# Filler matmuls on TensorE in the waits of a decoder layer's router and after its last normalisation

**Profile.** One profiled execution on the slowest core, in us unless ns is written; L12 is line 12 of the kernel. 1 busy time (PEld: TensorE's weight loads), 2 busy tenths in 40 slices (PEclk: granted clock), 3 DMA queues, 4 the chain that ended last, 5 costly groups with the idle time before them and its releaser, 6 DMA issues. The chain is left out here.

```text
span 1740.2 us, 23286 instructions
## 1 busy us (share of the span) xinstructions
PE 1460.3 (84%) x9076; PEld 1197.8 (69%) x9076; DVE 823.7 (47%) x1292; ACT 620.3 (36%) x1132; POOL 210.8 (12%) x200
## 2 busy tenths in 40 slices
PE   5899899899999649997168997989999995699962
PEld 4698555899997547664157985559999975566631
DVE  2133566533334466653722236755333345666537
ACT  2241366422221226653223313653222212266532
POOL 0002000000000331111500110000000014111115
PEclk9999899899999759999579998999999996699985
DMA  6423200322222259973443132002222313599724
GB/s 233 126 68 141 97 2 2 112 83 81 87 73 84 94 229 351 356 294 127 150 150 119 62 142 97 2 30 99 83 82 79 123 42 144 208 349 353 293 97 153
DMA packets 71295, 239.13 MB, mean 137 GB/s; under 512 B 27946, under 2 KB 36024, under 8 KB 61516
## 3 DMA queue, kind: packets, MB, share of 16 engines
q1 hardware_dynamic: 61388, 218.41, 35.5%
q0 software_dynamic: 9792, 19.17, 3.1%
HBM read 224.00 MB, written 34.22 MB: 148 GB/s over the span
## 5 line engine op out<-in xcount | busy, mean ns | idle before, releaser
L1298 PE MATMUL ps<-xT_high,w_high 128*128 128x288 f32 x768 | 230.0, 299 | 15.3 <-DVE w_ring_low L1417 15.3
L1299 PE MATMUL ps<-xT_low,w_high 128*128 128x288 f32 x768 | 228.4, 297 | 0.0
L1300 PE MATMUL ps<-xT_high,w_ring_low 128*128 128x288 f32 x768 | 227.4, 296 | 0.0
L467 PE MATMUL ps<-z_w_high_part,oT_low 128*128 128x454 f32 (+1 forms) x320 | 121.6, 380 | 50.3 <-DVE z_w_ring_low L909 34.8
L1298 PEld LDWEIGHTS ps<-xT_high,w_high 128*128 128x128 f32 x768 | 146.4, 191 | 15.9 <-DVE w_ring_low L1417 15.5
L1300 PEld LDWEIGHTS ps<-xT_high,w_ring_low 128*128 128x128 f32 x768 | 146.9, 191 | 0.0
L1299 PEld LDWEIGHTS ps<-xT_low,w_high 128*128 128x128 f32 x768 | 146.8, 191 | 0.0
L1397 ACT ACTIVATE tanh_gate<-ps 128x576 f32<-128x576 f32 x48 | 31.3, 652 | 304.5 <-PE ps L1300 304.5
L1176 POOL TENSOR_SCALAR ln_rs<-ln_mv 128x1 f32<-128x1 f32 (+1 forms) x20 | 18.2, 912 | 881.1 <-DVE ln_mv L1170 880.8
L909 DVE TENSOR_TENSOR z_w_ring_low<-z_w_ring,z_w_high_part 128x908 fp32r<-128x908 f32 (+1 forms) x40 | 44.1, 1103 | 162.7 <-ACT z_w_high_part L781 162.7
L1669 PE MATMUL ps<-down,hidT 128*128 128x512 f32 x256 | 115.7, 595 | 5.2 <-ACT hidT L1720 2.7
(11 more groups left out here) (329 smaller groups left out, 3310.4 us busy)
## 6 DMA issues: line engine op xcount, KB each, us to landing
gate_up<-in_we SPq DMA_DIRECT2D x32, 2048.0 KB, 10.4
down<-in_we SPq DMA_DIRECT2D x32, 1024.0 KB, 9.0
w_ring<-in_wm SPq DMA_DIRECT2D x32, 640.0 KB, 3.9
z_w_ring<-in_wtm SPq DMA_DIRECT2D x32, 454.0 KB, 3.5
w_ring<-in_wm SPq DMA_DIRECT2D x16, 768.0 KB, 4.3
y_rows<-expert_rows SPq DMA_DIRECT2D x8, 1024.0 KB, 8.4
w<-in_w SPq DMA_DIRECT2D x2, 2048.0 KB, 8.0
sel_pages<-in_sel_pages SPq DMA_DIRECT2D x32, 128.0 KB, 2.0
```

Source lines behind the costliest of these rows:

```text
L467: pe.matmul(out, w[0], x[0], start=first, stop=False)
L1298: pe.matmul(out, w[0], x[0], start=first, stop=False)
L1299: pe.matmul(out, w[0], x[1], start=False, stop=False)
L1300: return pe.matmul(out, w[1], x[0], start=False, stop=last)
```

**Old kernel.**

- median of 3 runs: 1741.65 us (1741.12 to 1746.61)
- the profiled execution's own time: 1742.05 us
- its span, first to last instruction: 1740.2 us
- mean granted TensorE clock: 0.912 of full
- PE busy: 1460.3 us, 84%
- DVE, ACT, POOL busy: 823.7, 620.3, 210.8 us

**Task.**

```python
def trunk_layer(x, pos0, past, lw, w_router, b_router):
    m, st = token_mixers(x, pos0, past, lw)
    x = layer_norm(DN_ALPHA * x + m, lw['ln1_g'], lw['ln1_b'])
    f = moe_ffn(x, w_router, b_router, lw['w_gate'], lw['w_up'], lw['w_down'])
    x = layer_norm(DN_ALPHA * x + f, lw['ln2_g'], lw['ln2_b'])
    return x, st
```

```python
    hg = jnp.einsum('ntd,edf->ntef', h, w_gate)
    hu = jnp.einsum('ntd,edf->ntef', h, w_up)
    act = jax.nn.silu(hg) * hu * combine[..., None].astype(h.dtype)
    return jnp.einsum('ntef,efd->ntd', act, w_down)
```

**Modification.** Two local functions issue fp32 matmuls of constants (`ones` by the first 512 columns of the constants' tile) into a PSUM bank that nothing reads at the time: bank 7 in the first block, bank 0 in the second. Nothing waits for them and they signal nothing. They are in TensorE's queue ahead of its waits: 9 ahead of the wait for the choice, 7 ahead of the wait for the slots, 4 ahead of the wait for the gathered rows; in the second block 20 ahead of the first transposes, 2 after each tile's transposes, and 6 more at the end.

```diff
             @block.tensor
             def _(pe):
 
+                def keep_busy(times):
+
+                    for _ in range(times):
+                        pe.matmul(ps[:, 7, :], c["ones"], k.const[:, 0:512], start=True, stop=True)
+                keep_busy(9)
                 pe.wait_ge(sel_ready, 1)
...
                 last.then_inc(rank_done, 1)
 
+                keep_busy(7)
                 pe.wait_ge(lanes_ready, 1)
...
+                keep_busy(4)
                 pe.wait_ge(x_in[0], 16)
                 rows_t(0)
...
             @block.tensor
             def _(pe):
+                def keep_busy(times):
+
+                    for _ in range(times):
+                        pe.matmul(ps[:, 0, :], k.c["ones"], k.const[:, 0:512], start=True, stop=True)
+                keep_busy(20)
                 for i in range(NTT):
                     norm.transposes(pe, i)
+                    keep_busy(2)
+                keep_busy(6)
```

**Effect.** The edit hardly moved the run time (+0.36%).

The changed kernel took 1749.84 us (median of 10 runs, 1745.45 to 1755.72); the kernel before, timed in the same rounds on the same chip, took 1742.62 us (10 runs, 1740.02 to 1747.41). The ratio is 1.0036, with a 95% interval of 1.0020 to 1.0052: slower by 6.3 us, 3.5 to 9.1 us. (A ratio in this document is not the quotient of the two medians, which would be 1.0041 here; the two can differ a little.) The prediction was a ratio of 1.0025 and 1746 us, with a range of 1738 to 1754. The profiled execution of after took 1750.01 us.

A forecast was written before the change was run, and what follows sets the result against it. PE's clock, halved after idle waits in each layer's router and at its end, was taken as the bound. Router -3.0 and end +5.1 us per layer, +4.2 over two layers, on 1742.05 gave 1746 us, range 1738 to 1754.

The forecast's parts named there:

- The fillers at the layer's end: Behind the last tile: eight fillers end after the last store and delay the block's end, costing 5.1 us per layer.
- Case 4: Layer's end: the fillers there cost nothing, as the barrier counts only issue or another engine holds it; 1736 us, chance 0.12.
- case 5: Router and last block: the fillers never raise the clock; +47 us, 1789 us, chance 0.03.
- case 2: Last block: half clock at the fourth tile, the last eight fillers start cold; +12 us, 1754 us, chance 0.15.
- The ranks and the table: Router, first two waits: faster ranks bring 0, the faster table 0.8 us of 2.4, because DVE's weight splits decide.
- The first chunk: Behind the third wait: transposes gain 0.94 us, first `gate_up` up to 2.5; router taken at 3.0 us per layer.
- case 3: Router: the clock falls again in the third wait and the gain mostly vanishes; +7.8 us, 1750 us, chance 0.15.
- The last block's start: Ahead of the last block's first tile: twenty fillers, 19.9 us, just fit into 19.4 us or a little more.
- What is gained stays: Chunks behind the router: loads wait for PE's progress, so the pipeline moves as a whole and keeps the router's gain.
- Nothing comes back behind it: Next layer's start: all starts later by the tail's delay, some 12 us of idleness remain, so the loss isn't recovered.
- the sum of +4.2 us: Whole kernel: router -3.0 and layer's end +5.1 give +2.1 us per layer, over two layers.
- The likeliest case: Whole kernel: router gain and tail loss as summed, +1.4 to +8 us, 1743 to 1750 us, chance 0.55.

The follow-up runs named there:

- e4: The change with 14 in place of 6 fillers at the end, so 16 behind the last tile; 1765.48 us, ratio 1.0117.
- e5: e1 without the nine fillers ahead of the wait for the choice (7 and 4 stay); 1739.74 us, ratio 0.9970.
- e6: e1 with DVE's four weight splits moved behind the table and five fillers instead of seven in the second wait; 1735.06 us, ratio 0.9939.
- e9: The kernel before, with only DVE's order changed (ranks and table ahead of the weight splits), no fillers; 1745.12 us, ratio 1.0004.
- e1: The change without any filler in the layer's last block; the router's 9, 7 and 4 stay; 1738.11 us, ratio 0.9971.
- e3: The change without the eight fillers behind the last tile; the other last-block and router fillers stay; 1738.96 us, ratio 0.9981.
- e2: The change without the router's 9, 7 and 4 fillers; those of the last block stay; 1753.80 us, ratio 1.0060.
- e8: e1 with five fillers added at the start of each layer's projection, ahead of its first wait; 1738.51 us, ratio 0.9962.

**Why the prediction was right.**

**The fillers at the layer's end** were taken at 5.1 us per layer and measured at 5.09 and 5.10. The working held in its parts. Counted from the issue of the last store, the eight started after 1.08 us (predicted 872.1 - 871.04 = 1.1) and ended after 8.21 us (predicted 879.1 - 871.04 = 8.1). A filler was taken at 0.87 us; e4 gives 0.86. Eight are 6.9 us, so some 1.8 us of them cost nothing: the 1.0 us that PE had in hand, and 0.9 us because the last transposes were done earlier. The ninth to the sixteenth cost all of their 6.87 us. Case 4 is refuted by e4, and case 5 by the clock.

**The cold tail, case 2,** did not come. In after's windows of the last block the clock is mixed while the second tile passes, and full from the third tile on:

```profile
857.20:863.40 6.20, 4.96 (x12) 2.77 (x12) 5.97 (x7) 2.20 (x3) 5.90 (x5) 0.64 0.21 85
863.40:880.00 16.60, 13.32 (x48) 6.55 (x48) 4.42 (x3) 3.91 (x7) 4.37 (x6) 1.00 0.23 79
```

The case was to decide on a clock of 0.50 at the last group's start; it was 1.00. This stretch holds 24 transposes between 24 records of fillers, so it doesn't separate them, and what the Trainium skill says on transposes ("TensorE: Matmul & The Clock Gate", section "Part 4: PE-mode transpose") is neither confirmed nor refuted by it. A cold tail from it would have been worth +12 us, and is not what happened.

**The ranks and the table.** The ranks are worth 0 and the table 0.8 us, because DVE's splits stand in its queue: the table came 0.88 us earlier in both layers, e5 shows the nine fillers to be worth nothing as far as there, and e6 with e9 shows the splits to be the cause. Here the mechanism was right to the last tenth.

**The first chunk.** The router's gain was taken at 3.0 us per layer out of 4.2. Measured are 2.5 and 2.9 us in after's profile, 2.8 and 4.5 in e1's, 3.1 us on the mean of the ten layers with 9, 7 and 4 fillers, and 2.5 us per layer (1.6 to 3.5) from e1's time. That is more than the 1.2 us that case 3 left. The pieces fit too: 0.88 us for the table, 0.87 us for the transposes (`gate_up` begins 2.50 instead of 3.37 us after them; predicted 0.9), and for the first `gate_up` 2.5 us where the clock held (from 8.1 to 5.6 us, as predicted for full clock) and 0.9 to 1.0 us where it didn't. That the clock can fall again behind the third group was said, and in seven of ten layers it did. The choice of 3.0 us, between two outcomes of some 2.6 and 4.2 us, was a weighing and not a working; that the mean came out at 3.1 us is partly luck. The full gain was not quite a bound: e1's second layer had 4.5 us.

**The last block's start.** Twenty fillers just fit: in the first layer PE was ready 1.40 us before the first tile, in e3 0.16 us, and e3 shows them to cost nothing measurable.

**What was off.** "What is gained stays" is right on average but not in one execution, whose chunks scatter by more than the gain. "Nothing comes back behind it" is open in the other direction. The second layer's way to its ranks took 603.86 to 606.11 us in the four kernels with fillers in the last block, and 601.28 to 604.78 in the six that have neither these nor fillers in `front`. The means are 604.7 and 602.6 us. In after the projection stays cold for 6.2 us after its start:

```profile
889.60:895.80 6.20, 6.15 (x16) 5.46 (x17) 5.87 (x5) 3.72 (x4) 0.00 (x0) 0.50 0.14 55
```

In e1 it was at half clock for about 3.1 us. But e1 has no filler in the last block and took 604.78 us all the same, and e2's time (+10.5 us) leaves only 0.3 us for such a cost, with an interval of some 2 us to either side. If there is a cost of the tail for the next layer, it is not shown.

So the sum of +4.2 us stands against a measured +6.3 (3.5 to 9.1), and against +5.4 from the two halves measured apart. The likeliest case was the true one, with both of its mechanisms. Of after's +7.8 us in the profiled execution the two terms explain +4.8 us; the rest is in the second layer's way to its ranks and in the chunks, both as large as the scatter of these stretches. The time lies just past the 0.3% that the prediction gave as its bound, on the slower side, with the interval reaching to both sides of it.

**What to carry to other kernels.**

Filler matmuls pay where a wait ends in dense TensorE work that is on the path, as in this router, and cost their length, 0.86 us for each fp32 one, where a barrier stands behind them that waits for the engine's last matmul; here only the first 1.8 us of them were hidden behind a store. Before adding them, look at who takes up the result: a faster TensorE brought the table 0.9 us while VectorE had other work queued ahead, and 3.7 us once that work stood behind. Neither edit shows its full worth alone (fillers 0.9971, order 1.0004, together 0.9939), so here the wait hidden behind its neighbour was found only by lifting both.

**What the runs showed of the hardware.**

The granted clock under the same fillers is not the same in each execution. In e8's first layer the table ran at half clock (on DVE 17.60 us after the ranks' start), in all other kernels with its router fillers within 0.3 us of 16.79 or, with the new order, of 13.98. e8's first layer and e4's second (17.04 us) are the two in which half clock fell on the table; in both the first `gate_up` then ran at full clock. The twenty fillers ahead of the first tile took 18.80 us in after's first layer, at a mean clock of 0.93:

```profile
828.10:848.20 20.10, 18.79 (x40) 8.05 (x40) 12.74 (x13) 2.48 (x2) 8.44 (x9) 0.93 0.69 236
```

And in the chunks, which have the same instructions in every kernel, the time differs by up to 5.2 us from one stretch to another, more than most of what was measured here; the terms could be separated only because the table and the layer's end nearly always repeat to 0.1 us.
